# Hybrid attention and state-space decoder block: order of projection units, alternating convolution buffers, a spread reload, one history pass

**Profile.** The page is one execution under the profiler, slowest core; times in us unless marked ns, Lnnn a source line. Parts: engine busy times, 40 slices in busy tenths (PEclk is TensorE's granted clock), DMA queues, the critical chain, the costliest instruction groups (busy, mean ns, idle before and its releaser), DMA issues.

```text
span 2643.6 us, 45982 instructions; the slowest of 8 cores (2621.0 to 2643.6 us)
## 1 busy us (share of the span) xinstructions
PE 2470.3 (93%) x16234; PEld 1453.6 (55%) x16234; DVE 1599.0 (60%) x2196; ACT 1287.9 (49%) x2539; POOL 331.3 (13%) x317
## 2 busy tenths in 40 slices
PE   5899989989999998999999999999999989999998
PEld 4576746747665554555555564646464634444443
DVE  4646686676576744458787878787878743111134
ACT  6624424424333464458676868686868644000012
POOL 0000000000000010011212121211111221233310
PEclk9899989999999999999999999999999999999999
DMA  9523523423433385253525344343444499577573
GB/s 250 132 51 65 77 57 76 81 57 69 78 68 67 61 104 92 56 84 73 96 69 85 88 80 93 73 100 73 92 80 90 71 202 144 131 140 143 112 188 130
DMA packets 207206, 256.40 MB, mean 97 GB/s; under 512 B 120708, under 2 KB 164996, under 8 KB 192520
## 3 DMA queue, kind: packets, MB, share of 16 engines
q0 software_dynamic: 131472, 130.30, 34.5%
q1 hardware_dynamic: 74792, 122.25, 14.8%
q10 hardware_dynamic: 720, 0.92, 0.2%
HBM read 348.33 MB, written 35.39 MB: 145 GB/s over the span
## 4 chain that ended last, share of the span: by engine, by line
PE 60%; DVE 15%; ACT 8%; issue 8%; DMA 7%; DVEq 1%; POOL 1%; SPq 0%; ACTq 0%; POOLq 0%
PE ps L706 23%; PE ps L747 11%; PE ps L761 9%; PE ps L875 7%; DVE arena L1479 4%; PE ps L998 3%; ACT arena L1216 2%; DMA xnT<-w_o 2%; PE ps L772 2%; DMA Gd<-arena 2%; DMA wbf<-wt 1%; ACT L1216 1%; DVE arena L1453 1%; PE ps L908 1%; DVE arena L1346 1%
## 5 line engine op out<-in xcount | busy, mean ns | idle before, releaser
L706 PE MATMUL ps<-xnT,wbf 128*128 128x512 bf16 x4352 | 969.2, 382 | 20.1 <-DMA wbf<-wt 16.5
L706 PEld LDWEIGHTS ps<-xnT,wbf 128*128 128x128 bf16 x4352 | 421.4, 98 | 523.4 <-issue 41.2
L747 PE MATMUL ps<-xnT,wbf 128*128 128x512 bf16 (+1 forms) x2048 | 446.5, 378 | 19.8 <-DVE arena L1339 19.8
L1479 DVE SCALAR_TENSOR_TENSOR arena<-arena,cst_s 128x1024 f32<-128x1024 f32 x264 | 345.3, 1308 | 39.6 <-ACT arena L1164 21.3
L747 PEld LDWEIGHTS ps<-xnT,wbf 128*128 128x128 bf16 x2048 | 195.1, 100 | 247.6 <-issue 40.6
L761 PE MATMUL ps<-wbf,xnT 128*128 128x256 bf16 x2368 | 265.0, 273 | 0.5 <-ACT arena L1062 0.4
L1604 POOL DMA_DIRECT2D wbf<-wt x145 | 111.8, 771 | 1194.4 <-PE ps L747 524.7
L761 PEld LDWEIGHTS ps<-wbf,xnT 128*128 128x128 bf16 x2368 | 250.5, 123 | 8.4 <-issue 0.8
L875 PE MATMUL ps<-wbf,xnT 128*128 128x256 bf16 x2048 | 228.8, 273 | 0.0
L875 PEld LDWEIGHTS ps<-wbf,xnT 128*128 128x128 bf16 x2048 | 199.2, 98 | 23.7 <-issue 0.2
L1362 DVE TENSOR_TENSOR arena<-ps,arena 128x512 f32<-128x512 f32 (+1 forms) x96 | 66.0, 687 | 231.6 <-PE ps L804 231.2
(11 more groups left out here) (167 smaller groups left out, 2981.5 us busy)
## 6 DMA issues: line engine op xcount, KB each, us to landing
wbf<-wt POOLq DMA_DIRECT2D x88, 1024.0 KB, 9.2
arena<-CSd SPq DMA_DIRECT2D x64, 512.0 KB, 3.9
wbf<-wt POOLq DMA_DIRECT2D x56, 512.0 KB, 7.5
arena<-x SPq DMA_DIRECT2D x24, 1024.0 KB, 12.3
Od<-arena SPq DMA_DIRECT2D x64, 128.0 KB, 2.5
arena<-Od SPq DMA_DIRECT2D x32, 256.0 KB, 3.1
Gd<-arena SPq DMA_DIRECT2D x32, 256.0 KB, 4.5
arena<-Gd SPq DMA_DIRECT2D x32, 256.0 KB, 7.8
```

Source lines behind the costliest of these rows:

```text
L706: ins = PE.matmul(out=bank(b0 + tt), lhsT=wb[:, kc, ct * 128:(ct + 1) * 128], rhs=rhs(koff + kc, tt), start=(first and kc == 0), stop=(las ...
L747: ins = PE.matmul(out=bank(b0 + j + n)[:, 0:t1 - t0], lhsT=wb[:, kc, ct * 128:(ct + 1) * 128], rhs=m.xnT[:, kc, t0:t1], start=(kc == 0), s ...
L1479: V.scalar_tensor_tensor(out=m.cacc[k % 2], in0=m.xraw[h][:, t:t + 1024], scalar=cst[:, C_CW + cti * 4 + t:C_CW + cti * 4 + t + 1], in1=m. ...
```

**Starting point.**

- median of 3 runs: 2637.82 us (2637.73 to 2799.68)
- the profiled execution: 2644.67 us, span 2643.6 us, slowest of 8 cores (2621.0 to 2643.6)
- TensorE matmul busy: 2470.3 us, 93% of the span
- VectorE busy: 1599.0 us, 60%
- ScalarE busy: 1287.9 us, 49%
- GpSimd busy: 331.3 us, 13%
- granted TensorE clock, by core: 0.982 to 0.991 of full speed
- TensorE busy in 0 to 100 us: 68.6 us
- TensorE busy in 2100 to 2250 us (gate units with the reload): 131.9 us, DMA engines busy throughout

**Reference program.**

```python
xn = rms_norm(h, norm_w[layer])
proj = xn @ w_in[layer]
q, k, v, z_attn, z_ssd, xbc, dt_raw, gate_logits = jnp.split(proj, split_idx, axis=-1)
...
attn = dilated_mixture_attention(q, k, v)     # 3 groups (dilation 1, 4, 16) x 8 heads of 128, after partial rope on q and k
y_attn = (attn * jax.nn.silu(z_attn)) @ w_attn_br[layer]
# ssd_mixer: a causal convolution of 4 taps on x, B, C; SiLU; a scan over chunks of 128 tokens, 8 groups of 8 heads
xbc = jax.nn.silu(causal_depthwise_conv(xbc, conv_w, conv_b))
chunk_states = jnp.einsum("bclgn,bcgjl,bclgjp->bcgjpn", bm, decay_to_end, xdt)
...
y_ssd = ssd @ w_ssd_br[layer]
gates = jax.nn.sigmoid(gate_logits.reshape(b, s, N_BRANCHES, D_MODEL) + gate_b[layer])
h = h + (gates[:, :, 0] * y_attn + gates[:, :, 1] * y_ssd) @ w_out[layer]
return rms_norm(h, final_norm_w)
```

**Change tried.** Five parts are edited. In an attention step the value units stand between and behind the key units. The convolution's `xraw` buffer goes by the number of the convolution, as `cacc` does, and no longer by the half of the tokens; the three zero columns of a first half are copied each time. The attention's first SiLU-gate tile (`za`, head block 0) is computed by blocks of 128 tokens (`zb`) as the input's blocks are transposed. The reload of the mixer's outputs waits for the last convolution of group 7 in place of the last halo product; its first two pieces go behind z units of group 7, and the five others behind every second gate unit from 16 to 24. The history products of a group are 2 times 8 products of 256 columns in place of 4 times 8 of 128, with one copy of bank 5 in place of four. Two `xh` buffers of 256 columns hold their operands.

```diff
         self.BH = carve(79872, [128, 8, 128], BF16)
-        self.xh = [carve(81920 + i * 2048, [128, 8, 128], BF16) for i in range(2)]
+        self.xh = [carve(o, [128, 8, 256], BF16) for o in (81920, 109088)]
         self.xact = [carve(86016 + i * 2048, [128, NO], BF16) for i in range(2)]
         self.xraw = [carve(90624 + i * 4112, [128, 1028], F32) for i in range(2)]
+        self.zeros = carve(90112, [128, 4], F32)
...
     blks = {2: list(range(16)), 1: [r * 4 + n for r in range(4) for n in (1, 2, 3)], 0: list(range(7, 16))}[g]
-    out = out[:2] + [("v", hb, g, tuple(blks[b4:b4 + 4])) for b4 in range(0, len(blks), 4)] + out[2:]
+    v = [("v", hb, g, tuple(blks[b4:b4 + 4])) for b4 in range(0, len(blks), 4)]
+    q, k = out[:2], out[2:]
+    out = q + v[:1] + k[:2] + v[1:2] + k[2:] + v[2:]
...
     za = [("za", hb, q) for hb in range(2) for q in range(2)]
-    q, k, v = qk[:2], qk[-4:], qk[2:-4]
+    q, k, v = qk[:2], [u for u in qk if u[1] == "k"], [u for u in qk if u[0] == "v"]
     klo = [("qk", "k", 0, 2, ((0, lo, lo + 512), (1, lo, lo + 512))) for lo in (0, 512)]
-    out = x("qrt", 0) + x("qrt", 1) + x("qe", 2)[:1] + x("e", 0) + x("rt", 2) + x("q", 3) + x("e", 1) + x("rt", 3) + x("e", 2) + x("e", 3)
+    zb = [("zb", 0, b // 4, b % 4) for b in range(8)]
+    out = x("qrt", 0) + x("qrt", 1) + x("q", 2) + x("e", 0) + x("rt", 2) + [zb[0]] + x("q", 3) + x("e", 1) + x("rt", 3) + [zb[1]] + x("e", 2) + [zb[2]] + x("e", 3) + [zb[3]]
     out += x("qr", 4) + [za[0]] + x("t", 4) + x("qr", 5) + x("q", 6) + x("e", 4) + x("r", 6) + x("qr", 7) + [za[2]]
-    out += x("t", 5) + x("t", 6) + x("e", 5) + x("t", 7) + x("e", 6) + x("e", 7)
+    out += x("t", 5) + [zb[4]] + x("e", 5) + x("t", 6) + [zb[5]] + x("e", 6) + x("t", 7) + [zb[6]] + x("e", 7) + [zb[7]]
...
-X_NEEDED = {("za", 0, 0): 3, ("za", 0, 1): 7, ("qk", "k", 0, 2, ((0, 0, 512), (1, 0, 512))): 11, ("qk", "k", 0, 2, ((0, 512, 1024), (1, 512, 1024))): 15}
+X_NEEDED = {("qk", "k", 0, 2, ((0, 0, 512), (1, 0, 512))): 11, ("qk", "k", 0, 2, ((0, 512, 1024), (1, 512, 1024))): 15}
...
                     out.append(("tr",) + units[s - 2][1:])
-                if s >= 3 and units[s - 3] in x[::2]:
-                    out.append(("hist", g, units[s - 3][2]))
+                if s == 14:
+                    out.append(("hist", g))
...
+    def reload(q4):
+        SP.wait_ge(*ev.at("proj", "conv", 7, 3, 0))
+        SP.wait_ge(*ev.at("YGT", 3, 7))
+        SP.dma_start(out=m.xnT[:, q4 * 4:(q4 + 1) * 4, 0:NO], in_=m.YGT[q4 * 512:(q4 + 1) * 512, :].rearrange("(k p) t -> p k t", p=128),
+                     ).then_inc(*ev.sig("yt_landed", "YT", by=16))
...
             SP.dma_start(out=m.Gd[p * 128:(p + 1) * 128, :], in_=m.gst).then_inc(*ev.sig("gate_stored", "Gd", p, by=16))
-            if p in (17, 18, 19, 20):
-                q4 = p - 17
+            if p in (16, 18):
+                reload((p - 16) // 2 + 2)
+            elif p in (20, 22, 24):
+                q4 = (p - 20) // 2
                 if q4 == 0:
-                    SP.wait_ge(*ev.at("halo mm", 7))
                     SP.wait_ge(*ev.at("YGT", 6, 7))
-                SP.dma_start(out=m.xnT[:, q4 * 4:(q4 + 1) * 4, 0:NO], in_=m.YGT[q4 * 512:(q4 + 1) * 512, :].rearrange("(k p) t -> p k t", p=128),
-                             ).then_inc(*ev.sig("yt_landed", "YT", by=16))
-            elif p in (21, 22, 23):
-                q4 = p - 21
-                if q4 == 0:
                     SP.wait_ge(*ev.at("taps", 7, 3, 1))
                     SP.wait_ge(*ev.at("silu", 7, 3, 1))
                     SP.wait_ge(*ev.at("tm mm", 7, 3, 1))
-                    SP.wait_ge(*ev.at("hist mm", 7, 3))
+                    SP.wait_ge(*ev.at("hist mm", 7))
                 SP.dma_start(out=m.YTb[:, q4 * 4:(q4 + 1) * 4, :], in_=m.YGT[2048 + q4 * 512:2560 + q4 * 512, :].rearrange("(k p) t -> p k t", p=128),
                              ).then_inc(*ev.sig("ytb_landed", "YTb", by=16))
+        elif it in (("z", 7, 1, 0), ("z", 7, 0, 1)):
+            reload(it[3])
...
             free[b0] = free[b0 + 1] = it
-        elif kind == "za":
+        elif kind == "zb":
+            _, hb, q, ci = it
+            b0 = 2 * SLOT["za", hb, q]
+            PE.wait_ge(*ev.at("xnT", 4 * q + ci))
+            if ci == 0:
+                wb = tile(("za", hb))
+                wait_bank(b0, b0 + 1)
+            for kc in range(KC):
+                ins = PE.matmul(out=bank(b0 + ci // 2)[:, (ci % 2) * 256:(ci % 2 + 1) * 256], lhsT=m.xnT[:, kc, 1024 + (q * 4 + ci) * 128:1152 + (q * 4 + ci) * 128],
+                                rhs=wb[:, kc, 0:256], start=(kc == 0), stop=(kc == KC - 1))
+            if ci == 3:
+                ins.then_inc(*ev.sig("projected", "proj", "za", hb, q))
+                free[b0] = free[b0 + 1] = ("za", hb, q)
+        elif kind == "za" and it[1]:
...
         elif kind == "hist":
-            _, g, i = it
+            g = it[1]
             PE.wait_ge(*ev.at("tm", g, 4, 0))
-            PE.wait_ge(*ev.at("tm", g, i, 0))
+            PE.wait_ge(*ev.at("tm", g, 3, 0))
             wait_bank(5)
-            for c in range(8):
-                ins = PE.matmul(out=bank(5)[:, 128:256], lhsT=m.BH[:, c, :], rhs=m.xh[i % 2][:, c, :], start=(c == 0), stop=(c == 7))
-            ins.then_inc(*ev.sig("history_state", "hist mm", g, i))
-            free[5] = ("hist", g, i)
+            for j in range(2):
+                for c in range(8):
+                    ins = PE.matmul(out=bank(5)[:, j * 256:(j + 1) * 256], lhsT=m.BH[:, c, :], rhs=m.xh[j][:, c, :], start=(c == 0), stop=(c == 7))
+            ins.then_inc(*ev.sig("history_state", "hist mm", g))
+            free[5] = ("hist", g)
...
             k = CONVS.index(it)
-            xr, cti, b0 = m.xraw[h], conv_ch(g, i), 2 * SLOT[it]
-            old = [x for x in CONVS[:k] if x[3] == h]
-            if old:
-                A.wait_ge(*ev.at("taps", *old[-1][1:]))
-            else:
-                A.wait_ge(*ev.at("zeroed"))
+            xr, cti, b0 = m.xraw[k % 2], conv_ch(g, i), 2 * SLOT[it]
+            if k >= 2:
+                A.wait_ge(*ev.at("taps", *CONVS[k - 2][1:]))
+            if k and CONVS[k - 1][3] and CONVS[k - 1][2] < 5:
+                A.wait_ge(*ev.at("halo moved", *CONVS[k - 1][1:3]))
...
                 A.wait_ge(*ev.at("xr", g, i, 0))
-                A.activation(out=xr[:, 0:3], in_=m.xraw[0][:, 1024:1027], func=AF.Copy).then_inc(*ev.sig("halo_moved", "halo moved", g, i))
+                A.activation(out=xr[:, 0:3], in_=m.xraw[(k - 1) % 2][:, 1024:1027], func=AF.Copy).then_inc(*ev.sig("halo_moved", "halo moved", g, i))
             else:
-                halo = [x for x in CONVS[:k] if x[2] < 5 and x[3] == 1]
-                if halo:
-                    A.wait_ge(*ev.at("halo moved", *halo[-1][1:3]))
+                if k == 0:
+                    A.wait_ge(*ev.at("zeroed"))
+                A.activation(out=xr[:, 0:3], in_=m.zeros[:, 0:3], func=AF.Copy)
...
                 if g:
-                    A.wait_ge(*ev.at("hist mm", g - 1, 3))
+                    A.wait_ge(*ev.at("hist mm", g - 1))
...
     V.wait_ge(*ev.at("ATd", 3))
-    V.memset(m.xraw[0][:, 0:3], 0.0).then_inc(*ev.sig("halo_zeroed", "zeroed"))
+    V.memset(m.zeros, 0.0).then_inc(*ev.sig("halo_zeroed", "zeroed"))
...
                 V.wait_ge(*(ev.at("conv copied", g, i, h) if t == 0 else ev.at("tap", g, i, h, t - 1)))
-                V.scalar_tensor_tensor(out=m.cacc[k % 2], in0=m.xraw[h][:, t:t + 1024], scalar=cst[:, C_CW + cti * 4 + t:C_CW + cti * 4 + t + 1],
+                V.scalar_tensor_tensor(out=m.cacc[k % 2], in0=m.xraw[k % 2][:, t:t + 1024], scalar=cst[:, C_CW + cti * 4 + t:C_CW + cti * 4 + t + 1],
                                        in1=m.cacc[k % 2], op0=ALU.mult, op1=ALU.add).then_inc(*ev.sig("conv_tap", *(("tap", g, i, h, t) if t < 2 else ("taps", g, i, h))))
         elif kind == "tr" and it[2] < 4 and it[3] == 0:
             _, g, i, h = it
-            if g or i >= 2:
-                V.wait_ge(*ev.at("hist mm", *((g, i - 2) if i >= 2 else (g - 1, i + 2))))
+            if g and i == 0:
+                V.wait_ge(*ev.at("hist mm", g - 1))
+            if g == 0 and i == 2:
+                V.wait_ge(*ev.at("nbias"))
             if g == 0 and i == 0:
                 V.wait_ge(*ev.at("whist"))
             V.wait_ge(*ev.at("tm mm", g, i, 0))
             hd = g * 8 + 2 * i
-            V.tensor_tensor(out=m.xh[i % 2].rearrange("p c (j q) -> p c j q", j=2), in0=bank(4).bitcast(BF16).rearrange("p (c j q) -> p c j q", c=8, j=2),
+            V.tensor_tensor(out=m.xh[i // 2][:, :, (i % 2) * 128:(i % 2 + 1) * 128].rearrange("p c (j q) -> p c j q", j=2), in0=bank(4).bitcast(BF16).rearrange("p (c j q) -> p c j q", c=8, j=2),
                             in1=m.whist[:, :, hd:hd + 2].unsqueeze(3).to_broadcast([128, 8, 2, 64]), op=ALU.mult).then_inc(*ev.sig("history_x", "tm", g, i, 0))
         elif kind == "hist":
-            _, g, i = it
```

(7 more changed lines are left out.)

**After the run.** About level: a run takes 0.36% less time than it did.

The changed kernel takes 2,632.42 us in the median of 20 runs, the kernel before 2,639.8 us beside it; the ratio is 0.9964 (95% interval 0.9952 to 0.9975), some 9.5 us. In later runs it was 1.0041 (1.0026 to 1.0056) of the kernel before beside it; the last experiment shows what differed. Runs in which a whole die was slowed for most of the run are left out of every ratio.

A forecast was written before the change was run, and what follows sets the result against it. TensorE, busy for 2,470.3 of 2,643.6 us, was taken to set the end, so only its idle time counted. The terms summed to 63 us, less 15 for returning waits, giving 2,590 us, range 2,565 to 2,622.

The forecast's parts named there:

- the new unit order in the attention: Attention: of 36 us that TensorE waits for rotary products and last rotated keys, 26 us were to be saved.
- values behind the keys end the second wait and give VectorE a unit to catch up for the first: Attention: value units end the 16.4 us wait for rotated keys and shorten the 19.8 us wait for rotary products.
- The opening: Start: gate products by block fill some of the transposes' 20.5 us wait for scaled input blocks; 6 us gained.
- The mixer: Mixer: 12 us from alternating convolution buffers, 5 from the wait for activated channels, 5 from wider history products.
- the wait for the halo copy: Mixer: bank 5 stays taken for 13.8 us by the halo copy; alternating buffers end this, 12 us.
- the history products: Mixer: 256 history products took 19.5 us; half as many, twice as wide, should save 5 us.
- The third: Mixer: of TensorE's 16.8 us of waiting for activated channels, 5 us were to be saved.
- The 15 us set aside for waits that come back: Whole kernel: waits taken away partly come back at the next one, so 15 us were deducted.
- The reload: Reload: TensorE waits 16.5 us for weights sharing DMA engines; moving two of seven pieces earlier and spreading the rest saves 9 us.
- The way to a slower kernel: Attention: value tiles landing 8 us late in each of 11 steps lose 88 us, giving about 2,678 us.

The follow-up runs named there:

- the last experiment: The changed kernel run once more with no edit, beside the changed kernel with both edits on one chip: 1.0041 (1.0026 to 1.0056) of the kernel before.

**Why the prediction was wrong.**

Forecast were 2,590 us with a range from 2,565 to 2,622; measured were 2,632.42 us, a ratio of 0.9964 where 0.982 was forecast. The main cause: the new unit order in the attention (from the first scoring product to the first gate unit) was to save 26 us, and the attention became 16.5 us longer (765.0 to 781.5 us in the median over the cores). Put alone into the kernel before, the new order made the whole kernel 1.0070 times as long (1.0048 to 1.0092); with the order taken out of the changed kernel again, the attention fell back to 764 us.

**The step that failed** is "values behind the keys end the second wait and give VectorE a unit to catch up for the first". The second wait is that of scoring for the last rotated keys, 16.4 us; the first is that for the rotary products, with which VectorE frees a PSUM bank, 19.8 us. As for the second wait, the step held: it went. Of the 16.4 us, 14.9 lay in three of the four steps of dilation 4, and the four became 16.4 us shorter. As for the first wait, it failed. The 19.8 us were read as a total, without asking in which steps they stood. In three steps of dilation 16, where 15.9 of them stood, VectorE also merges the heads of the block before: with a key unit that is 11.4 us of work, while TensorE turns a unit over in some 7.6. Merging stands ahead of the rotary products in VectorE's queue, so a key unit there frees its bank late. Before, with four key units at the end of the first of these steps, two waits of 1.9 and 3.3 us stood in it, and the last unit passed 4.6 us on to the scoring in the next step. With value units between, the first pair of key units costs 1.8 and 3.3 us, the second 2.1 and 3.3, and another 2.0 are waited for in the next step. The waiting is done twice. The wait for products rose from 19.8 to 43.3 us and the three steps by 22.4 us. With the products moved ahead of the merging in VectorE's queue, the wait fell to 18.1 us and the steps by 17.3 us.

**Not foreseen at all** was the softmax chain in the steps of dilation 1. Each step has two short units, a key part of 128 columns and a value unit of one block (some 1.9 us each), and TensorE waits behind a short unit for the exponential of the scores. The new order sets the two apart, and the chain is waited for at both: 10.0 us in four steps. With the old order in these steps alone they became 13.7 us shorter. With this and the products ahead of the merging together, the stretch from the first unit after the opening step to the first gate unit fell from 789.8 to 756.0 us, below the 772.4 of the kernel before: two separate losses. On the profiled cores they come to 22.4 and 10.0 us, with 1.4 in the last two units, against 16.4 saved.

**The opening** was forecast at 6 us and gained 5.9 (173.4 to 167.5 us to the first scoring product). The number was hit in part by luck: the wait that it was taken from, that of the transposes for scaled input, was 20.5 us and is 22.6. The gate units' own wait for transposed blocks fell from 4.9 to 1.2 us; where the rest came from is open. In later runs of the same kernel six of eight cores were granted 0.81 of the clock there and took 178 to 181 us, and the whole change came out as a loss (1.0041).

**The mixer** was forecast at 22 us, and its stretch up to the last z unit gained 9.9. Two of its three terms were right: the wait for the halo copy fell from 13.8 us to nothing, where 12 was forecast, and the history products took 15.3 us in place of 19.5, where 5 was forecast. The third, 5 us off the wait for activated channels, had the wrong sign: that wait rose from 16.8 to 21.7 us, and the wait for the cast state from 14.0 to 20.1. Why these two grew was not tried. The 15 us set aside for waits that come back were nearly all used up here (11.0).

**The reload** was forecast at 9 us and its stretch gained 13 (155.3 to 142.3 us): the wait for weights fell by 11.5 us, and the clock in the stretch rose from 0.96 to 0.99.

**The way to a slower kernel** that was named, value tiles landing late, did not occur: no wait for a weight tile stands in the attention of after. The order lost its time to waits for VectorE and ScalarE instead.

**What to carry to other kernels.**

A wait for an engine is read in the stage where it stands, with all that this engine has queued there: what stands ahead of the awaited instruction sets the wait, and changing the order of the consumer's units mostly chose who pays here, and how often. Before reordering, try putting what frees a shared buffer ahead of work that nobody waits for soon; here this was worth 18.6 us of the stretch, about as much as the whole order had lost (17.4). And in this kernel two short units next to each other showed a latency chain once (1.4 us); apart, each showed it.

**What the runs showed of the hardware.**

The granted clock of the opening had two outcomes with one program. In the first profile of the changed kernel all eight cores reached the first scoring product at some 168 us (166.9 to 169.5); in a later run six of eight took 178 to 181, and their clock stood at 0.81 from 75 to 200 us, between the two levels of 1.2 and 2.4 GHz, while TensorE was busy nearly throughout (24.5 of 25 us or more from 75 to 100 us). On the two other cores it was busy for 21.0 and 21.3 us of these 25. The clock was 0.87 from 200 to 225 us and 1.00 from 225 to 250 on all six, with TensorE as busy as before. Whether the chip or the time makes the difference between the two runs is open. The low clock went with 10 to 13 us more to the first scoring product, and some 8 us in the step behind the opening step (70.2 to 70.7 in place of 62.7 us).

The Trainium skill ("TensorE: Matmul & The Clock Gate", section "Seeing it yourself") describes a peak-current limiter that holds a whole die at 13/16 of the clock, 0.81, once three of its cores run dense products. The level agrees with these rows; the scope does not, since cores 2 and 3 of the same die stood at 0.93 to 1.00 in the same stretches, and in its first profile the changed kernel kept all eight cores at a mean of 0.986 to 0.992 over the whole span.

A stall of 3.3 us cost more than its length: the clock had been at 1.00 through the wait, its mean was 0.66 in the 5 us behind it, part of them at 0.50 (the level of 1.2 GHz), and the unit there took 8.75 us and not 7.07. Where the waits were fewest, there was less of this, but not none: with the products ahead of the merging and the old order in dilation 1, the clock stood at 0.50 for 17.1 and 27.3 us of the stretch on the two cores at full clock in the opening, against 27.3 to 34.1 us in the changed kernel.
